# Expert weights loaded and awaited in 1 MB halves, both bias products moved ahead of the second gate chunk

**Profiler page.** How to read it: one execution, slowest core, us unless ns; L and a number is a source line. 1 busy time by engine, 2 the same in 40 slices (tenths; PEclk the granted TensorE clock), 3 DMA queues, 4 the chain that set the end, 5 groups by cost and what they waited for, 6 DMA issues and landing times.

```text
span 2518.3 us, 31966 instructions
## 1 busy us (share of the span) xinstructions
PE 2452.5 (97%) x13068; PEld 1670.1 (66%) x13068; DVE 1100.6 (44%) x1700; ACT 904.6 (36%) x1446; POOL 176.6 (7%) x162
## 2 busy tenths in 40 slices
PE   8999899999999999999999999999999999999998
PEld 6888678888887688897977788444444444444433
DVE  5446475554555655468776645311111211111111
ACT  5435464444445454475654643201111110101111
POOL 1000200000002000050710000000000000000000
PEclk9999999999999999999999999999999999999999
DMA  7546665555555665433432337999999999999997
GB/s 255 185 171 216 224 250 186 184 193 185 184 192 212 256 231 187 156 135 130 161 112 89 137 129 243 398 430 431 431 431 430 432 430 431 430 430 432 430 431 334
DMA packets 72789, 688.34 MB, mean 273 GB/s; under 512 B 8322, under 2 KB 8466, under 8 KB 12272
## 3 DMA queue, kind: packets, MB, share of 16 engines
q1 hardware_dynamic: 69680, 675.98, 68.6%
q0 software_dynamic: 3008, 10.95, 1.3%
HBM read 683.76 MB, written 1.05 MB: 272 GB/s over the span
## 4 chain that ended last, share of the span: by engine, by line
PE 80%; DMA 9%; DVE 5%; ACT 4%; issue 2%; POOL 0%; SPq 0%; ACTq 0%; DVEq 0%
PE bank L445 39%; PE bank L3007 21%; DMA work<-in_stream 4%; DMA ring<-in_stream 4%; PE bank L2954 4%; PE bank L1912 4%; PE bank L2996 2%; PE bank L483 2%; ACT split_r L400 2%; DVE ring_r L411 1%; DVE work L1970 1%; PE bank L764 1%; PE bank L2312 1%; PE bank L1099 1%; PE bank L1298 1%
## 5 line engine op out<-in xcount | busy, mean ns | idle before, releaser
L411 DVE TENSOR_TENSOR ring_r<-ring,split_r 128x2048 fp32r<-128x2048 f32 (+1 forms) x211 | 476.9, 2284 | 354.3 <-ACT split_r L400 354.0
L445 PE MATMUL bank<-split_r,xT_r 128*128 128x512 f32 (+1 forms) x1760 | 550.0, 390 | 9.7 <-DVE ring_r L411 9.3
L400 ACT CAST split_r<-ring 128x2048 fp32r<-128x2048 f32 (+1 forms) x228 | 429.1, 1905 | 158.3 <-PE bank L445 123.6
L445 PEld LDWEIGHTS bank<-split_r,xT_r 128*128 128x128 f32 x1760 | 331.3, 189 | 79.3 <-issue 12.5
L445 PE MATMUL bank<-ring_r,xT_r 128*128 128x512 f32 (+1 forms) x880 | 341.4, 388 | 0.0
L445 PE MATMUL bank<-split_r,work_r 128*128 128x512 f32 x960 | 301.0, 391 | 0.5 <-DVE ring_r L411 0.5
L3007 PE MATMUL bank<-ring,work 128*64 128x512 f32 x1152 | 259.4, 598 | 4.2 <-DMA ring<-in_stream 2.6
L445 PEld LDWEIGHTS bank<-split_r,work_r 128*128 128x128 f32 x960 | 180.2, 188 | 38.1 <-DVE ring_r L411 0.9
L445 PEld LDWEIGHTS bank<-ring_r,xT_r 128*128 128x128 f32 x880 | 166.7, 189 | 32.2
L445 PE MATMUL bank<-ring_r,work_r 128*128 128x512 f32 x480 | 186.8, 389 | 0.0
L3007 PEld LDWEIGHTS bank<-ring,work 128*64 128x64 f32 x1152 | 79.2, 137 | 153.7 <-issue 146.2
(11 more groups left out here) (409 smaller groups left out, 3064.8 us busy)
## 6 DMA issues: line engine op xcount, KB each, us to landing
ring<-in_stream SPq DMA_DIRECT2D x256, 1024.0 KB, 5.0
ring<-in_stream SPq DMA_DIRECT2D x72, 2048.0 KB, 26.3
split<-in_stream SPq DMA_DIRECT2D x48, 2048.0 KB, 27.1
work<-in_stream SPq DMA_DIRECT2D x24, 2048.0 KB, 27.5
xT<-in_stream SPq DMA_DIRECT2D x24, 2048.0 KB, 26.6
x<-in_stream SPq DMA_DIRECT2D x24, 1024.0 KB, 25.7
work<-in_stream SPq DMA_DIRECT2D x24, 1024.0 KB, 27.6
row<-in_rows POOLq DMA_DIRECT2D x6, 512.0 KB, 4.4
```

The source lines that it names most:

```text
L400: act.copy(hi, self.part(half, self.ring)).then_inc(*up("half_hi", half.h))
L411: dve.tensor_tensor(self.part(half, self.ring_lo), self.part(half, self.ring), hi.bitcast(F32), ALU.subtract).then_inc(*up("half_lo", half.h))
L445: mm = self.nc.tensor.matmul(out, a[x][a_at], w[y][w_at], start=start and n == 0, stop=stop and n == 2)
```

**Starting point.**

| what | value |
|---|---|
| time, median of 3 runs | 2519.65 us (2519.04 to 2519.84) |
| the profiled execution: its time, its span | 2519.66 us, 2518.3 us |
| busy share of the span, TensorE matmul / VectorE / ScalarE | 97% / 44% / 36% |
| bytes over DMA | 688.34 MB, mean 273 GB/s |
| DMA share, last 15 of 40 slices but the last one | 9 tenths or more, 398 to 432 GB/s |
| loads of 2048 KB, to ring / split / work / xT | 72 / 48 / 24 / 24 |
| loads of 1024 KB of the split slot, to x / work | 24 / 24 |

**Computes.**

```python
def expert_block(args):
    xe, e = args
    gu = xe @ w_gate_up[e] + b_gate_up[e]
    gate = jnp.minimum(gu[:, :D_FF_2], SWIGLU_LIMIT)          # 7.0
    up = jnp.clip(gu[:, D_FF_2:], -SWIGLU_LIMIT, SWIGLU_LIMIT)
    act = (up + 1.0) * gate * jax.nn.sigmoid(SWIGLU_ALPHA * gate)
    return act @ w_down[e] + b_down[e]
...
yb = yb * row_w[:, None].astype(yb.dtype)
out = jnp.zeros_like(tok_ext).at[row_tok].add(yb)[:n_tok]
```

**Patch.** Every slot becomes a pair of halves of 1 MB, each filled by a load of its own with a semaphore of its own. TensorE waits for the first half ahead of the first 8 matmuls of a chunk, and for the second half ahead of the other 8. The two bias products, which stood behind the second gate chunk and the second up chunk, now both stand ahead of the second gate chunk, and VectorE's two clips wait for the last matmul of the second gate chunk and of the second up chunk. A slot is still freed as a whole.

```diff
--- before.py
+++ after.py
@@ -2676,7 +2676,7 @@
                       self.work[:, slot5:slot5 + CHUNK]]
         self.h2T = view(self.xf, 0, KD, SEQ)
         x, end = self.x[:, :, :].rearrange("p m d -> p (m d)"), view(self.work, 14336, MT * D)
-        self.slots = [[slot] for slot in self.slots] + [[self.xf[:, 0:CHUNK]], [x, end]]
+        self.slots = [[slot[:, 0:HALF], slot[:, HALF:CHUNK]] for slot in (*self.slots, self.xf)] + [[x, end]]
         ew = ROUNDS * N_EXP + 1
         self.xs, self.squares, self.gate, self.silu = take(MT, D), take(D), take(512), take(512)
         assert at[0] == 7168
@@ -2919,17 +2919,13 @@
 
     def w_tiles(self, slot):
 
-        parts = self.slots[slot]
-        n = 4 // len(parts)
-        return [v.rearrange("p (k n) -> p k n", k=n)[:, k, :] for v in parts for k in range(n)]
+        return [v.rearrange("p (k n) -> p k n", k=2)[:, k, :] for v in self.slots[slot] for k in range(2)]
 
     def sp_chunk(self, at_chunk, slot, key, use):
 
-        src, parts = self.t["stream3"], self.slots[slot]
-        for j, to in enumerate(parts):
-            from_ = src[at_chunk, :, j * HALF:(j + 1) * HALF] if len(parts) > 1 else src[at_chunk]
-            mark = (key, use) if j == len(parts) - 1 else ()
-            self.nc.sync.dma_start(to, from_).then_inc(*self.s.up(f"dma_w{slot}", *mark))
+        for j, to in enumerate(self.slots[slot]):
+            self.nc.sync.dma_start(to, self.t["stream3"][at_chunk, :, j * HALF:(j + 1) * HALF]).then_inc(
+                *self.s.up(f"dma_w{slot}_{j}", key, use))
 
     def sp_first_turn(self):
 
@@ -3000,9 +2996,10 @@
     def pe_pair(self, q, par, bank, lhsT, k0, start, stop):
 
         slot, use = self.slot_of(par, q)
-        self.nc.tensor.wait_ge(*self.s.at(f"dma_w{slot}", "next", use, back=1))
         w = self.w_tiles(slot)
         for k in range(4):
+            if k % 2 == 0:
+                self.nc.tensor.wait_ge(*self.s.at(f"dma_w{slot}_{k // 2}", "next", use, back=1))
             for h in range(2):
                 mm = self.nc.tensor.matmul(self.bank[bank][h * SLOTS:(h + 1) * SLOTS, :], lhsT(k0 + k),
                                            w[k][:, h * 512:(h + 1) * 512], start=start and k == 0, stop=stop and k == 3)
@@ -3024,11 +3021,11 @@
         for m in range(MT):
             tr = pe.transpose(bank[2][:, m * P:(m + 1) * P], self.PW[:, m, :], self.ident)
         tr.then_inc(*up("PW_turned", par))
-        self.pe_pair(1, par, 0, lambda k: self.xg[:, k, :], 4, False, False)
-        pe.matmul(bank[0][:, :], self.sel, self.bias_r[:, 0], start=False, stop=True).then_inc(*up("gate_up", 0, par))
+        pe.matmul(bank[0][:, :], self.sel, self.bias_r[:, 0], start=False, stop=False)
+        pe.matmul(bank[1][:, :], self.sel, self.bias_r[:, 1], start=True, stop=False).then_inc(*up("biased", par))
+        self.pe_pair(1, par, 0, lambda k: self.xg[:, k, :], 4, False, True)
         for c in range(2):
-            self.pe_pair(2 + c, par, 1, lambda k: self.xg[:, k, :], 4 * c, c == 0, False)
-        pe.matmul(bank[1][:, :], self.sel, self.bias_r[:, 1], start=False, stop=True).then_inc(*up("gate_up", 1, par))
+            self.pe_pair(2 + c, par, 1, lambda k: self.xg[:, k, :], 4 * c, False, c == 1)
         pe.wait_ge(*at("Pm", "next", par))
         pe.wait_ge(*at("gate_min", par))
         self.pe_gather(("next", par), range(0, 4))
@@ -3057,9 +3054,11 @@
     def dve_expert(self, par, e, column):
         dve, at, up, bank = self.nc.vector, self.s.at, self.s.up, self.bank
         self.dve_choose(bass.ds(column + 1, 1), ("next", par))
-        dve.wait_ge(*at("gate_up", 0, par))
+        slot, use = self.slot_of(par, 1)
+        dve.wait_ge(*at(f"used_w{slot}", use))
         dve.tensor_scalar(self.gate, bank[0][:, :], 7.0, None, ALU.min).then_inc(*up("gate_min", par))
-        dve.wait_ge(*at("gate_up", 1, par))
+        slot, use = self.slot_of(par, 3)
+        dve.wait_ge(*at(f"used_w{slot}", use))
         dve.tensor_scalar(self.a, bank[1][:, :], 7.0, -7.0, ALU.min, ALU.max).then_inc(*up("up_clip", par))
         dve.wait_ge(*at("up_clip", par))
         dve.wait_ge(*at("swish", par))
```

**Predicted.** The prediction took the weight stream as the limit over the last experts, with the chain behind its last landing setting the end. 2519.65 - 2.3 + 5 gave about 2522 us; it predicted 2521.5, range 2516 to 2528.

**Effect.** New time over old: 1.0024, so close to no change.

The changed kernel takes 2525.27 us (median of 20 runs, 2520.81 to 2528.32), the kernel before in the same comparison 2519.31 us (20 runs). The ratio is 1.0024, with an interval of 1.0017 to 1.0031: slower by 6 us, or 0.24%. The profiled execution took 2525.47 us, its span is 2524.1 us against 2518.3 us before.

A forecast was written before the change was run, and what follows sets the result against it.

The forecast's parts named there:

- the weight stream is the limit: Over the last experts: DMA share 1.01 at 431 GB/s; TensorE waits once an expert, for the second up chunk.
- The price of a split: In the weight stream: 0.03 us for each split chunk, 168 times, so 5 us added.
- The gain at the end: Behind the last landing: 1.8 us of matmuls and the up bias of 0.43 us leave the path, about 2.3 us once.
- the likeliest case: Whole kernel: 2521.5 us, a little below the sum of about 2522, as the price may be nothing.
- the dearest split that the scatter allowed: In the weight stream: 0.06 us for a split, twice the estimate, within intervals of 29.16 to 29.23 us.
- Within 0.2%: Whole kernel: time within 0.2% of the kernel before, chance 0.67; faster had 0.08, slower 0.25.
- The strongest way to the slow side: In the weight stream: a split costs 0.06 us, the stream ends 10 us later, time 2527.5 us; slower had chance 0.25.

**Why the prediction was right in its terms and low in one size.**

**What bounds the kernel.** The prediction said that in the last experts the weight stream is the limit, that TensorE waits there for one chunk of each expert, and that the chain behind the last awaited landing sets the end. This held; after the change TensorE waits for each half of that chunk. The spans of the profiled executions differ by 5.8 us, and that is the stream's 7.37 us from its eighth load to the last awaited landing, 0.37 us of a later start, and 1.94 us less behind that landing.

**The main cause.** The kernel is slower because halved loads move their bytes in rows of 8 KB where they were 16 KB, and the stream, which is full for more than 900 us, pays for each row. With only the rows changed to 8 KB, and loads of 2 MB, waits and matmul work as before, the kernel took 2525.49 us, a ratio of 1.0025 (1.0015 to 1.0034), and six chunks took 29.41 us; the kernel before has 29.21, the changed one 29.44. In that run the 16 DMA engines share 21504 more rows, 1344 each, and from the eighth load to the last awaited landing its stream takes 6.42 us longer than the one before: about 4.8 ns a row. Over so long a stretch single executions scatter: with the bias products moved alone it took 907.88 us, 3.03 more than before, though ten experts took 29.21 us each as before. The pace over ten experts is the firmer reading, and it gives the same: 0.20 us for the 42 rows that an engine has more in each expert is 4.8 ns. The trace's own records say the same in kind: a row of 8 KB is on record with 309 ns, one of 16 KB with 611, 7 ns less than two of the others (618); since records of one engine overlap a little (the share is 1.01), the landings are the better measure.

One thing stays open. In both kernels with 8 KB rows, each of them is half of a 16 KB row of the weights in memory, and the other half is read by another load. Weights that lie in memory as whole rows of 8 KB were not tried, so no run tells whether a shorter row costs this or a row read in two halves.

The Trainium skill, "DMA: Bandwidth & Descriptors", section "Why small descriptors are slow (HBM only)", gives each packet a fixed cost of about three cycles and shows it at 256 bytes. A fixed cost for each run of bytes agrees in kind with the 4.8 ns here; that a cost still shows at 8 KB is this kernel's finding.

**The price of a split was the mis-sized term.** The prediction read it from the one slot that was split before: six chunks with it 29.22 us, without it 29.19, so 0.03 us for a split chunk and 5 us in all, an estimate that it called as large as its scatter. It counted loads and didn't ask what in a split costs time; the split slot had 8 KB rows too, so its price held both the rows and the added loads. Between the kernels of before and after, an expert has 5.25 more split chunks on average (7 of 8 slots, six chunks) and 0.23 us more, which is 0.044 us for one, and 7.4 us over the stream. Of this 0.20 us an expert are the rows. The other 0.03 us are what differs between the changed kernel and the run with 8 KB rows in whole loads: the packet count has 2688 more there (93872 - 91184), the 16 short semaphore writes of each added load. That those are the cause of the last 0.03 us wasn't shown by a run of its own: the one meant for it, loads of 64 partitions, ran into another limit.

**The gain at the end.** 2.3 us were forecast, half of the last awaited chunk's matmuls and the up bias. The chain shows 1.94 us. With the halves awaited together it is 1.71 us longer, so the halves give 1.71 us (the forecast had 1.8); counted from the landing it is 1.81 us, as TensorE then begins 0.14 us after it and not 0.04. The bias gives 0.23 us and not 0.43: with the bias moved alone the gather behind the up chunk takes 2.82 us where it took 2.62, now that it follows the 16 matmuls directly. In all earlier experts both gains only lengthen the wait for the next landing, as forecast: from about 0.9 us an expert to about 1.05, in two waits.

**The outcome.** The sum with the measured sizes, +0.37 + 7.37 - 1.94, is 5.8 us; the forecast of 2521.5 us had placed the likeliest case at +2 us, and 2525.27 us lies in its range of 2516 to 2528. The direction was right, but the change is 6 us, three times the likeliest case; the range holds it only because it reached as far as the dearest split that the scatter allowed, which is caution and not foresight. "Within 0.2%" had the largest chance and the measured 0.24% is just outside it, on the side that had 0.25. The strongest way to the slow side, a price of 0.06 us for a split, was the right way to the slow side; 0.044 us is between it and the estimate.

**The rivals.** The moved bias products and the changed waits of VectorE were not the cause: alone they gave 2519.89 us, a ratio of 1.0002 (0.9993 to 1.001). Nor were the waits for halves: with both halves awaited at once the stream kept its 29.44 us and the kernel its loss (1.0028). Nor was it SyncE, with 168 more loads to issue. Between 1650 and 2450 us it waits only 181.8 us for slots to come free, 706.5 before, and spends most of the rest in its issues; but the DMA share is 1.01 all the while, and with 8 KB rows in the old number of loads, where SyncE still waited 318.6 us for slots, nearly the whole price was there.

**What to carry to other kernels.**

When a weight stream fills the DMA engines for most of a stage, waiting on smaller pieces shortens only the chain behind the last landing, once, while whatever the smaller pieces cost is paid on every piece: multiply both before choosing (here 1.9 us against 168 times 0.044 us). If the shorter chain is wanted, it should pay to split only the loads that end on it and leave the others with long rows in each partition; no run here tried it. A price read from differences of 0.03 us between landings needs many of them, or a longer baseline: over ten experts the two streams differ by 2.3 us, where single intervals scatter by 0.1 us.

**What the runs showed of the hardware.**

A load of 64 partitions with rows of 16 KB halved the stream: 220 GB/s at a DMA share of 1.01, where loads of 128 partitions ran at 431, and the kernel took 3336.13 us. In the records of the trace a row of 16 KB took 1189 ns in the median and not 611, so the engines were busy twice as long with the same bytes. The Trainium skill, "SBUF — State Buffer", section "Door 1: The DMA port swizzle (why `[64,N]` ≈ `[32,N]`)", says that partitions 0 to 63 and 64 to 127 each reach only 8 of the 16 ports; half the rate agrees with it.

Loads of 1 MB with 8 KB rows that stand in a full queue are nearly as good as those of 2 MB: 427 to 428 GB/s against 430 to 431. And TensorE's gather took 0.20 us longer when it followed the expert's matmuls directly than when the one bias matmul stood between.
